# Post-norms shared by VectorE and GpSimd, early squares, high parts first, and constant matmuls in the norms' gaps

### What does this kernel compute?

```python
def rms_norm(x, g):
    xf = x.astype(F32)
    y = xf * lax.rsqrt(jnp.mean(xf * xf, axis=-1, keepdims=True) + EPS)
...
for l in range(DEPTH):
    ...
    u = modulate(rms_norm(x, g_pre_mix[l]), sh1, sc1) @ w_in[l]
    ...
    mix = jnp.concatenate([merge(o_a), o_b, merge(o_c), o_d], axis=-1) @ w_out[l]
    x = x + gt1 * rms_norm(mix, g_post_mix[l])
    ffn = swiglu(modulate(rms_norm(x, g_pre_ffn[l]), sh2, sc2), w_ffn_in[l], w_ffn_out[l])
    x = x + gt2 * rms_norm(ffn, g_post_ffn[l])
    ...
```

### What does the change do?

Post-norm: f_t is multiplied by its gain columns chunk by chunk while the product still runs (chunks 0 to 6, on VectorE, after GpSimd has squared them). The root goes first to PSUM for VectorE and then to SBUF for GpSimd. Chunks 2 and 5 are normed and added to x by GpSimd, the six others by VectorE in pairs, with the intermediate in PSUM. Squares: the ones-product of GpSimd's summed squares stands ahead of the last chunk of the sublayer's last tile, and after the mixer ScalarE squares the last tile straight from its bank, ahead of copying it. Products side by side: the two passes of both tiles on h_hi come ahead of the pass on h_lo, with a wait for each. In the gaps, TensorE multiplies ones by the constants into unused columns of a bank: 8 (or 5) matmuls of 256 columns behind the late mean square, and 3 (or 2) behind the next one. In layer 0 the loads of further modulation weights follow GpSimd's post-norm.

```diff
+X_POOL = (2, 5)
+X_VECTOR = tuple(c for c in range(NC) if c not in X_POOL)
...
@@ gpsimd
                     link(pool.tensor_tensor(sq[:, 1 if b == 0 else 0, 0:T], f, f, ALU.mult))
+                    pool.sem_inc(f_sq, 1)
...
+            def post_norm(m, T):
+                pool.wait_ge(rstd_copy, m + 1)
+                for n, c in enumerate(X_POOL):
+                    pool.wait_ge(f_gg, gained(m, c))
+                    link(pool.tensor_tensor(f_t[:, c, 0:T], f_t[:, c, 0:T], rstd[:, 0:T], ALU.mult))
+                    pool.tensor_tensor(x[:, c, 0:T], x[:, c, 0:T], f_t[:, c, 0:T], ALU.add).then_inc(x_upd_p, 1)
@@ scalar, copy_phase
+                    if squared and b == N_OUT - 1:
+                        act.activation(as_product(lnms[:, 0:T], T), product_of(ps[b % 2], T), ACT.Square)\
+                           .then_inc(sq_ready, 1)
+                        nsq[0] += 1
...
+            def late_inverse_root(T):
+                root_logarithm(T)
+                act.activation(ps[3][:, 0:T], lnms[:, 0:T], ACT.Exp, scale=-0.5).then_inc(rstd_ready, 1)
+                act.activation(rstd[:, 0:T], lnms[:, 0:T], ACT.Exp, scale=-0.5).then_inc(rstd_copy, 1)
@@ tensor, side_by_side
                 for n, k in enumerate(order):
-                    ready(n)
+                    pe.wait_ge(hhi_ready, base + (n + 1) * parts)
                     for u in range(2):
-                        mm = passes(2 * g0 + u, k, rhs_hi, rhs_lo, T, n == 0, n == kc - 1)
+                        one_pass(2 * g0 + u, k, w_hi, rhs_hi, T, n == 0, False)
+                        one_pass(2 * g0 + u, k, w_lo, rhs_hi, T, False, False)
+                    pe.wait_ge(hlo_ready, base + (n + 1) * parts)
+                    for u in range(2):
+                        mm = one_pass(2 * g0 + u, k, w_hi, rhs_lo, T, False, n == kc - 1)
@@ tensor, product_phase
+                        if closing and b == 2 * n - 1 and k == kc - 1:
+                            early_mean_square(T)
                         mm = passes(2 * g0 + b, k, rhs_hi, rhs_lo, T, k == 0, k == kc - 1)
...
+            def early_mean_square(T):
+                late[0] += 1
+                pe.wait_ge(sq_sum, late[0])
+                for lo, hi, _ in STREAMS[:2 if T == TOK else 1]:
+                    pe.matmul(ps[2][:, lo:hi], ones, sq[:, 1, lo:hi], start=True, stop=False)
+
+            def late_mean_square(g0, T, at_end=False):
+                pe.wait_ge(sq_ready, nsq[0] + 1)
+                for lo, hi, _ in STREAMS[:2 if T == TOK else 1]:
+                    mm = pe.matmul(ps[2][:, lo:hi], ones, lnms[:, lo:hi], start=False, stop=True)
                 mm.then_inc(sq_used, 1)
                 nsq[0] += 1
+                if not at_end:
+                    pe.wait_ge(bank_free[1], g0 + N_OUT // 2 + 1)
+                    keep_clock(8 if T == TOK else 5)
+
+            def keep_clock(n):
+                for _ in range(n):
+                    pe.matmul(ps[1][:, 512:TOK], ones, consts_row, start=True, stop=True)
@@ tensor, the layers
                 mean_square(TOK)
+                if l:
+                    keep_clock(3)
...
                 mean_square(T)
+                keep_clock(3 if full[l] else 2)
@@ vector
+            def gain_in(m, c, T):
+                dve.wait_ge(f_sq, (NC - 1) * m + c + 1)
+                for lo, hi, v in STREAMS[:2 if T == TOK else 1]:
+                    dve.tensor_scalar(f_t[:, c, lo:hi], f_t[:, c, lo:hi], col_gg[:, c, v:v + 1], None, ALU.mult)\
+                       .then_inc(f_gg, 1)
@@ vector, lo_phase
                         split_lo(k + 2)
+                        if norm is not None and k > 2 * g0:
+                            gain_in(norm, k - 2 * g0 - 1, T)
@@ vector, post_norm
-                for c in range(NC + 1):
-                    if c < NC:
-                        for lo, hi, v in st:
-                            dve.scalar_tensor_tensor(f_t[:, c, lo:hi], f_t[:, c, lo:hi], col_gg[:, c, v:v + 1],
-                                                     rstd[:, lo:hi], ALU.mult, ALU.mult).then_inc(pn_m, 1)
-                    if c:
-                        dve.wait_ge(pn_m, nm[0] + c * len(st))
-                        dve.tensor_tensor(x[:, c - 1, 0:T], x[:, c - 1, 0:T], f_t[:, c - 1, 0:T], ALU.add)\
-                           .then_inc(x_upd, 1)
+                for n0 in range(0, len(X_VECTOR), 2):
+                    for n in (n0, n0 + 1):
+                        c, y = X_VECTOR[n], psum[:, TOK * (n % 2):TOK * (n % 2) + TOK]
+                        if n >= 2:
+                            dve.wait_ge(x_upd, nx[0] + n - 1)
+                        if c < NC - 1:
+                            dve.tensor_tensor(y[:, 0:T], f_t[:, c, 0:T], ps[3][:, 0:T], ALU.mult).then_inc(pn_m, 1)
+                        else:
+                            for lo, hi, v in st:
+                                dve.scalar_tensor_tensor(y[:, lo:hi], f_t[:, c, lo:hi], col_gg[:, c, v:v + 1],
+                                                         ps[3][:, lo:hi], ALU.mult, ALU.mult).then_inc(pn_m, 1)
+                    for n in (n0, n0 + 1):
+                        c, y = X_VECTOR[n], psum[:, TOK * (n % 2):TOK * (n % 2) + TOK]
+                        dve.wait_ge(pn_m, nm[0] + (n + 1 if c < NC - 1 else n + len(st)))
+                        dve.tensor_tensor(x[:, c, 0:T], x[:, c, 0:T], y[:, 0:T], ALU.add).then_inc(x_upd, 1)
```

More of the change, by code:

```diff
@@ L325, in hybrid_kernel @@
         hhi_ready, hlo_ready = sem("h_hi_ready"), sem("h_lo_ready")
-        x_upd, pn_m = sem("x_updated"), sem("post_norm_scaled")
+        x_upd, x_upd_p, pn_m = sem("x_updated"), sem("x_updated_by_gpsimd"), sem("post_norm_scaled")
+        f_sq, f_gg, rstd_copy = sem("f_squared"), sem("f_gained"), sem("rstd_copied")
         mix_done = sem("mixer_done")
@@ L434, in hybrid_kernel, with gained, x_ready @@
         STEPS = [steps_after(l) for l in range(DEPTH)]
+        def gained(m, c):
+            return sum((NC - 1) * len(STREAMS[:2 if full[k // 2] else 1]) for k in range(m)) \
+                + (c + 1) * len(STREAMS[:2 if full[m // 2] else 1])
+        def x_ready(engine, m, c):
+            if c in X_POOL:
+                engine.wait_ge(x_upd_p, len(X_POOL) * m + X_POOL.index(c) + 1)
+            else:
+                engine.wait_ge(x_upd, len(X_VECTOR) * m + X_VECTOR.index(c) + 1)
         def first_units(k):
@@ L505, in _ @@
             for c in range(0, NC, 2):
-                sp.wait_ge(x_upd, 2 * DEPTH * NC - NC + c + 2)
+                for k in range(2):
+                    x_ready(sp, 2 * DEPTH - 1, c + k)
                 sp.dma_start(outT[:, c:c + 2], x[:, c:c + 2, 0:LAT]).then_inc(s_out, 16)
@@ L590, in _ @@
                 tp, T = TP[l], width[l]
+                squares(tp["wout"], 0, N_OUT, T)
                 if l == 0:
-                    squares(tp["wout"], 0, N_OUT, T)
+                    pool.wait_ge(x_back, 32)
+                post_norm(2 * l, T)
+                if l == 0:
                     ada_loads(12, 28)
-                else:
-                    squares(tp["wout"], 0, N_OUT, T)
                 squares(tp["out", len(FFN_CHUNKS) - 1], 0, N_OUT, T)
+                post_norm(2 * l + 1, T)
         @block.scalar
@@ L613, in split_hi, with copy_phase @@
                        .then_inc(w_hi_done, 1)
-            def copy_phase(g0, n, dst, b0, T):
+            def copy_phase(g0, n, dst, b0, T, squared=False):
                 for b in range(2 * n):
@@ L749, in mean_square, with root_logarithm, inverse_root @@
                 inverse_root(T)
-            def inverse_root(T):
+            def root_logarithm(T):
                 act.wait_ge(sq_used, nsq[0])
                 link(act.activation(lnms[:, 0:T], ps[2][:, 0:T], ACT.Ln, bias=eps_c[:, 0:1], scale=1.0 / D))
+            def inverse_root(T):
+                root_logarithm(T)
                 act.activation(rstd[:, 0:T], lnms[:, 0:T], ACT.Exp, scale=-0.5).then_inc(rstd_ready, 1)
+            def late_inverse_root(T):
+                root_logarithm(T)
+                act.activation(ps[3][:, 0:T], lnms[:, 0:T], ACT.Exp, scale=-0.5).then_inc(rstd_ready, 1)
+                act.activation(rstd[:, 0:T], lnms[:, 0:T], ACT.Exp, scale=-0.5).then_inc(rstd_copy, 1)
             def late_mean_square(T):
@@ L759, in late_mean_square @@
                 nsq[0] += 1
-                inverse_root(T)
+                late_inverse_root(T)
             def pre_norm(T, ready):
@@ L816, in _ @@
                 else:
-                    pre_norm(TOK, lambda c: act.wait_ge(x_upd, 2 * l * NC - NC + c + 1))
+                    pre_norm(TOK, lambda c: x_ready(act, 2 * l - 1, c))
                 projections(l)
@@ L834, in _ @@
                     act.activation(h_hi[:, c, 0:T], f_t[:, c, 0:T], ACT.Copy).then_inc(hhi_ready, 1)
[L835 to L839, removed]
+                copy_phase(tp["wout"], N_OUT // 2, f_t, 0, T, True)
+                late_inverse_root(T)
```

(97 more changed lines are left out.)

### What does the profiler show before the change?

One profiled execution on the slowest core, in us unless ns is written; L12 is line 12 of the kernel. 1 busy time (PEld: TensorE's weight loads), 2 busy tenths in 40 slices (PEclk: granted clock), 3 DMA queues, 4 the chain that ended last, 5 costly groups with the idle time before them and its releaser, 6 DMA issues.

```text
span 1799.4 us, 24672 instructions
## 1 busy us (share of the span) xinstructions
PE 1677.4 (93%) x10460; PEld 1494.1 (83%) x10460; DVE 980.1 (54%) x1627; ACT 598.6 (33%) x802; POOL 144.4 (8%) x190
## 2 busy tenths in 40 slices
PE   2799998999799999999999979899899799999996
PEld 1699987679599999999999959797677588888885
DVE  7988756851575555556554363663862533233335
ACT  2334423752432222221122243543462432322231
POOL 1010001003100000000000310000203000000003
PEclk9899999999899999999999989999999899999998
DMA  8262225012133343433333202212502133333333
GB/s 345 70 210 69 95 78 111 28 71 71 47 96 115 131 139 116 131 129 123 125 128 94 82 24 74 60 59 55 113 23 75 43 97 103 94 94 102 97 95 105
DMA packets 81198, 176.22 MB, mean 98 GB/s; under 512 B 38992, under 2 KB 40048, under 8 KB 81088
## 3 DMA queue, kind: packets, MB, share of 16 engines
q1 hardware_dynamic: 67264, 122.70, 22.4%
q0 software_dynamic: 13824, 51.94, 8.6%
HBM read 172.52 MB, written 2.10 MB: 97 GB/s over the span
## 4 chain that ended last, share of the span: by engine, by line
PE 83%; DVE 6%; ACT 2%; issue 1%; DMA 0%; DVEq 0%; ACTq 0%
PE psum L861 70%; PE psum L1024 2%; PE psum L1035 2%; PE psum L1058 2%; DVE f_t L1318 1%; PE psum L1089 1%; DVE x L1322 1%; PE psum L912 1%; PE psum L947 1%; DVE s_sb L1395 1%; PE psum L1154 1%; DVE ha L1539 1%; PE psum L936 1%; PE psum L954 1%; PE psum L1137 0%
## 5 line engine op out<-in xcount | busy, mean ns | idle before, releaser
L861 PE MATMUL psum<-h_hi,w_hi 128*128 128x384 f32 (+1 forms) x1872 | 558.2, 358 | 29.0 <-DVE h_lo L1303 27.5
L861 PE MATMUL psum<-h_lo,w_hi 128*128 128x384 f32 (+1 forms) x1872 | 546.2, 351 | 0.0
L861 PE MATMUL psum<-h_hi,w_lo 128*128 128x384 f32 (+1 forms) x1872 | 545.8, 351 | 0.0
L1212 DVE TENSOR_TENSOR w_lo<-raw,w_hi 128x1024 fp32r<-128x1024 f32 x194 | 241.8, 1247 | 553.9 <-ACT w_hi L612 552.7
L861 PEld LDWEIGHTS psum<-h_hi,w_hi 128*128 128x128 f32 x1872 | 341.2, 190 | 58.6 <-issue 34.9
L612 ACT ACTIVATE w_hi<-raw 128x1024 fp32r<-128x1024 f32 x194 | 205.6, 1060 | 478.9 <-DMA raw<-in_wstream 478.7
L861 PEld LDWEIGHTS psum<-h_lo,w_hi 128*128 128x128 f32 x1872 | 344.9, 189 | 20.3 <-issue 1.4
L861 PEld LDWEIGHTS psum<-h_hi,w_lo 128*128 128x128 f32 x1872 | 344.4, 189 | 19.8
L1225 DVE CUSTOM_DVE_ANT_0 psum<-ada_w,c_b 128x1024 f32<-128x1024 f32 x144 | 177.4, 1232 | 13.5 <-DMA ada_w<-in_adaT 4.0
L861 PE MATMUL psum<-hid_lo,w_hi 128*128 128x384 f32 (+1 forms) x528 | 157.8, 352 | 0.0
L861 PE MATMUL psum<-hid_hi,w_lo 128*128 128x384 f32 (+1 forms) x528 | 157.8, 352 | 0.0
(11 more groups left out here) (179 smaller groups left out, 1462.7 us busy)
## 6 DMA issues: line engine op xcount, KB each, us to landing
raw<-in_wstream SPq DMA_DIRECT2D x196, 512.0 KB, 3.5
ada_w<-in_adaT POOLq DMA_DIRECT2D x80, 512.0 KB, 4.5
ada_0a<-in_adaT SPq DMA_DIRECT2D x6, 1024.0 KB, 14.1
x<-in_xT POOLq DMA_DIRECT2D x4, 1536.0 KB, 10.9
na_r<-in_rpb SPq DMA_DIRECT2D x64, 64.0 KB, 3.7
ada_0b<-in_adaT SPq DMA_DIRECT2D x2, 1024.0 KB, 19.0
out_xT<-x SPq DMA_DIRECT2D x4, 512.0 KB, 2.8
sw_m<-in_swamask SPq DMA_DIRECT2D x2, 960.0 KB, 5.9
```

The costliest lines, as they stand in the source:

```text
L861: mm = pe.matmul(ps[u][:, at:at + hi - lo], w[:, slot, k], r[:, k, lo:hi], start=first, stop=last)
L1212: dve.tensor_tensor(w_lo[:, k % RING].rearrange("p c n -> p (c n)"), raw[:, k % RING], w_hi[:, k % RING].rearrange("p c n -> p (c n)").bit ...
```

### How fast was the old version?

| | |
|---|---|
| Time, median of 3 runs | 1803.31 us (1799.87 to 1804.64) |
| The profiled execution | 1801.22 us, span 1799.4 us |
| TensorE matmul busy | 1677.4 us, 93% of the span |
| VectorE, ScalarE, GpSimd busy | 980.1, 598.6, 144.4 us |
| TensorE's clock granted, mean | 0.979 of full |
| Seam of layer 0 between mixer and feed-forward: last product, first product of the next | 463.81 us, 492.86 us |
| Same seam in layer 1 | 1398.08 us, 1419.23 us |

### What did the forecast say?

Bound by a serial chain between sublayers, where TensorE has no products. Gains of 8.2 + 7.3 + 6.7 (gaps), 2.3 (end) and 1.3 (first projection) sum to 25.8 us: 1777.5, rounded up to 1779 us for waits; range 1769 to 1791 us.

### Did it help?

About level: a run takes 0.29% less time than it did.

The changed kernel takes 1797.61 us (median of 7 runs, 1794.3 to 1799.02), the kernel before 1802.2 us beside it (7 runs, 1799.19 to 1804.64): a ratio of 0.9971, 95% interval 0.9962 to 0.998, or 5 us. The forecast was 1779 us.

The account below looks back on a forecast made before the run.

Parts of the forecast that it names:

- post-norm, tail of ones-products, squaring from the bank, in the three gaps: Gaps between sublayers: post-norm about 4 us, ones-products' tail 1.5 us, squaring 0.85 us after layer 0's mixer; layer 1: 4 us.
- first products behind the three gaps: Next sublayer's first products: about 3 us saved at each layer 0 gap, 2.7 us at layer 1's.
- the early ones-product: Ones-product moved from ScalarE's shadow into the product phase: costs 1.3 us; squaring from the bank returns 0.85 us, mixer's gap only.
- the end: Kernel's end, after the last products: gains 2.3 us by its shorter post-norm.
- first projection: The first projection, ahead of layer 0's recurrence: gains 1.3 us.
- terms for the first two gaps: Net gains at layer 0's two 768-token gaps, behind mixer and feed-forward: stated as 8.2 us and 7.3 us.
- Squaring from the bank: ScalarE squaring the last tile from its bank gives back 0.85 us, at the mixer's gap only.
- First products at full clock, and only one low pass behind the last chunk: Behind a gap: starting on high parts, one low pass last, full clock instead of 0.76, saves about 3 us.
- The post-norm is 4 us shorter and the ones-products' tail 1.5 us: 768-token gaps: VectorE's post-norm 15.4 to about 10.5 us, about 4 us net; TensorE's tail 2.86 to about 1.3 us.
- The strongest way to a slower kernel: Chunk-by-chunk gains of f_t hold 28 weight tiles back 1 us each, gaps' gain spent: 1806 us; slower given 0.02.

### Why was the prediction wrong?

The kernel became 5 us faster (ratio 0.9971), not 24 us. The direction was right and the size was not. The main cause: the three gaps between sublayers and the last post-norm did become 18.0 us shorter in the profiled execution, but 15.0 us came back elsewhere, 11.7 us in the product stretches and 3.3 us at the end. The largest single part of what came back, 6.5 us, is the ones-product of the summed squares placed ahead of a sublayer's last matmuls: with that alone put back behind them the kernel took 1787.8 us (ratio 0.9914), 10 us less, of which about 5.4 us are its place and the rest is a better course of the clock in that execution.

The gap behind the mixer of layer 0 is called the first here, that behind its feed-forward the second (both 768 tokens), and that behind the mixer of layer 1 the third (512 tokens). The sum of the forecast, term by term, against the two profiled executions (us gained):

| term | forecast | profiled |
|---|---|---|
| post-norm, tail of ones-products, squaring from the bank, in the three gaps | 15.9 | 11.5 |
| first products behind the three gaps: their earlier start, less their longer run | 8.7 | 2.4 |
| the early ones-product | -2.6 | -6.5 |
| the end | 2.3 | -0.3 |
| first projection | 1.3 | -0.2 |
| no term: the clock inside the product stretches, third tiles elsewhere, rest | 0 | -3.9 |
| together | 25.6 | 3.0 |

The forecast's own terms for the first two gaps add up to 8.1 and 7.2 us, not 8.2 and 7.3; that changes nothing.

- *The early ones-product costs 1.3 us, part of which returns at the mixer's gap.* Mis-sized, and charged at two of its four places. It cost 1.3 us each in the mixer and the feed-forward of layer 0, as the forecast said: that feed-forward, counted from its third tile, took 534.05 instead of 532.75 us, and 532.75 us again with it put back. In layer 1, for which the sum had no such term, it cost 0.9 us at the mixer and 3.0 us at the feed-forward, where TensorE also waited 2.0 us for GpSimd's squares. That the late product stood in the shadow of ScalarE's square and VectorE's add was right. Put back, it made the way behind the last products 1.1 us longer in all. The wait could be seen coming: in the kernel before, GpSimd's last addition of squares ended at 1781.94 us, no earlier than the last product.
- *Squaring from the bank gives back 0.85 us at the mixer's gap.* Right: the last tile's ones-product began 0.90 instead of 1.83 us behind the last product of the first gap, 0.93 us sooner.
- *First products at full clock, and only one low pass behind the last chunk: 3 us a gap.* The largest miss. The first product did come 1.4 us sooner after the ones-products at the first two gaps, and there 1.4 us sooner after VectorE's first scaled chunk (2.05 instead of 3.42 us in the first). But the first two tiles then took 0.8 us longer up to the third tile (19.09 instead of 18.31 us), so that 0.6 us a gap was left. The constants behind the second mean square did not keep the clock: 0.50 was granted at 492 to 494 us, and in the kernel before at 494 to 496 us. In the kernel with the ones-product put back, where the clock held here, the two tiles took 18.43 us, still no less than before. And with both tiles finishing together TensorE idled 0.6 us for ScalarE's evacuation ahead of the third tile, for which the forecast had no term. With the last chunk finished tile by tile those waits were gone, and at most 1.4 us of time with them.
- *The first projection gains 1.3 us.* It started at 58.52 instead of 59.80 us, and TensorE then waited 2.44 instead of 0.61 us for VectorE's recurrence at 152 us. Nothing was left, and behind that wait the clock fell at 153.5 us, which cost another 1.5 us.
- *The post-norm is 4 us shorter and the ones-products' tail 1.5 us.* The mechanism was right, the size too large. Up to the end of the ones-products the second gap became 4.3 us shorter instead of 5.5, the third 3.7 instead of 4. In the first it was 3.5 us, because the clock fell to its lower level at 474 us in spite of eight constant matmuls, and the ones-products took 12.29 us against 10.60 us. I took TensorE out of the sum; with VectorE faster, its eight products of 1.29 us are the pace, and GpSimd's two chunks, at 1.8 us an operation instead of the 1.3 to 1.6 us assumed, are the next. In a kernel with six of the eight ones-products cut to 64 columns, which leaves most squares out of the mean, the three gaps became only 0.6 us shorter.
- *The end gains 2.3 us.* The last x came 3.0 us sooner behind the last product, but the end now waits for GpSimd: its drain ends 7.8 us behind its last operation, which moved from 1781.9 to 1788.4 us. From the last x to the end it is 6.46 us instead of 3.15. With the last post-norm on VectorE alone it was 3.2 us again. The forecast had no term for it. The Trainium skill's page "VectorE: DVE Perf Modes", section "The DRAIN you can't avoid", gives the drains around a program as about 12 ns on all engines; SyncE's, 7 ns, and VectorE's, 17 ns, are near that, GpSimd's 7750 ns in the kernel before is not, and the measurement decides.
- *The strongest way to a slower kernel, gains chunk by chunk holding weight tiles back,* did not show: in the feed-forward of layer 0, with seven gained chunks, the stretch from the third tile on was 532.75 us, as before, once the ones-product was put back.
- *What carried the gain.* Without the constant matmuls the changed kernel took 1806.0 us (ratio 1.0013): slower than before the change. By the ratios they are worth 7.6 us; the two profiled executions differ by 4.8 us, 2.7 us of it in the second gap and 1.9 us in the third. The forecast treated the clock as something that is either held or not, and summed as if it were held everywhere.

Another 1.9 us went in layer 1's mixing, where the clock was 0.50 at 1280 to 1282 us in the changed kernel and full before and in two of the experiments. Why it falls in some kernels there and not in others is not settled. Nor do three edits add up: with the ones-product late, the last chunk tile by tile and the last post-norm on VectorE the kernel took 1789.9 us, no better than the 1787.8 us of the first alone. In the profiled executions the clock fell in the first two gaps with the three (12.30 us of ones-products each) and not with the one (10.60 us).

### What carries over to other kernels?

Work moved out of a gap is paid in full where it lands if the engine is saturated there, as the ones-product was with 1.3 us in the feed-forward of layer 0. Ask first whether it stood in the shadow of another engine in the gap, and look in the trace of the kernel before whether what it needs is ready at its new place: GpSimd's sum was ready at 1781.94 us, the last product ended at 1781.93 us. Add up a gain at the first products together with what follows them: an earlier start with a longer run is not a gain. When one engine's share of a lockstep chain is cut, write down the next two (here eight ones-products of 1.29 us, and two GpSimd chunks of 3.6 us) before booking the whole saving, and follow each gain to the next wait on another engine. Keep GpSimd out of the last microseconds of a program.

### What was unexpected of the hardware?

- GpSimd's drain ended 7.9 us after its last operation in the kernel before (1781.94 to 1789.9 us), and 7.8 us after it in the changed one. An estimate from these: as the end lies 3.15 us behind the last x, it is free only if GpSimd finishes about 5 us ahead of the last x.
- The granted clock can fall with few idle stretches around: in the first gap between sublayers it did so after 3.6 us of constants and 2.0 us of idle. Of ten 768-token gaps in the profiled executions of five kernels with the constants, the ones-products took 12.3 us in four and 10.6 us in six; without them, 12.4 and 13.2 us. The Trainium skill's page "TensorE: Matmul & The Clock Gate", Part 1, says that "the default state is throttled, and activity releases the throttle", and that the same kernel meets the change at different points from run to run; by that rule, constants shift the odds and fix nothing. The ten gaps agree, and so do four executions of one kernel (the ones-product put back), 1784.81 us at a mean granted clock of 0.989 to 1791.65 us at 0.985. In the profiled executions of kernels with small edits elsewhere, the stretches that the edit did not touch moved by 2 to 4 us.
- GpSimd's additions of 128x768 took 1.82 us each while VectorE ran its own post-norm, and 1.85 us in the mixer's squares while VectorE was idle, in the kernel before too. The profile page's mean of 1.28 us, from which the forecast took its 1.3 to 1.6 us, is of the squarings alone and mixes 768 columns (1.49 us) with 512 (1.08 us).
